# Last block's down products tile by tile, from weights kept whole in unread columns of the operand

## The chip, the cores and the metric

The kernel runs on the 8 cores of one Trainium2 chip. Each core computes one of the 8 sequences of the batch; the cores exchange nothing. The metric is the device time in microseconds of the slowest core. A core has TensorE (PE in the profile: matrix products), VectorE (DVE), ScalarE (ACT), GpSimd (POOL), and SyncE (SP), which issues most DMAs. Each engine works its own instructions in order and waits on semaphores.

## The reference, cut to what matters

One decoder layer on x (8 sequences of 4096 tokens, width 1024): attention and a gated MLP form `mix`, then three layer norms follow with a feed-forward part of inner width 2816 between the first two, and a gate between the last two. The change is in the last two lines.

```
x = _layernorm(ALPHA * x + mix, ln1_g[i], ln1_b[i])
a = _causal_dwconv(x @ w_ff_a[i], conv_w[i], conv_b[i])
ff = (jax.nn.gelu(a, approximate=False) * (x @ w_ff_b[i])) @ w_ff_down[i]
x = _layernorm(ALPHA * x + ff, ln2_g[i], ln2_b[i])
gate = jax.nn.sigmoid(x @ w_ple_gate[i] + b_ple_gate[i])
ple = gate * (p[i] @ w_ple_in[i])
x = _layernorm(ALPHA * x + ple, ln3_g[i], ln3_b[i])
```

## The kernel before

A core treats its 4096 tokens in 8 blocks of 512 (`w` = 0 to 7), and a block in four tiles of 128 tokens (`tt` = 0 to 3). The inner width is cut in NF = 22 pieces of 128 (`f`).

In each block an up loop runs over f: `up` (line 732) makes 16 products 128x512 of the block's transposed, normalised x with the weights `w_ff_a` and `w_ff_b` of piece f; ScalarE and VectorE form the convolution, the gelu and their product, `gT[:, f]` (line 1319). Between them, the gates (`gate`, line 706, 16 products) and `ple` (line 716, 4 products) of the block before are done. Then comes the down stage, `down` (line 743): y = gT^T w_down, summed over f in two PSUM banks per tile.

The weights come from a DRAM copy in bf16, `tape`, in chunks of 128x1024 (256 KB). For up and down they go through a ring of NR = 11 buffers, filled by `ring_load` on SP (line 1656); each waits until the chunk that was in its buffer is used up. The down stage runs over two pairs of tiles: pair 0 (tiles 0 and 1) goes over the 22 chunks, pair 1 (tiles 2 and 3) goes over them backwards from the 9 that are still in the ring and loads 13 again. A chunk serves four products: two tiles by two halves. So the two tiles of a pair end together.

Behind the down stage, tile by tile: `add2` (VectorE, line 1245) adds the sum to x and sums the row; `rstd` (GpSimd, lines 1432 to 1442) and `squares` (ScalarE, line 903) make mean and deviation; `affine` (VectorE, lines 1204 and 1207) normalises. TensorE transposes the tile (`transposes`, line 691), ScalarE copies it to the operand CC (`copy_T`, line 963), TensorE does the gate and the ple, then `gate_bias` (VectorE, 1254), `tanh` (ScalarE, 969), `gate_times` (VectorE, 1263), `add3` (VectorE, 1275), a third mean, squares, rstd and affine, and `store` (SP, line 1623). In blocks 0 to 6 this lies under the next block's up loop, and the transposition is a DMA (`turn`, line 1685). Only in block 7 nothing comes behind it, and TensorE transposes. There its order is written out by hand: the transposes, gates and ples of tiles 0 and 1 stand at fixed places among the products of pair 1, the rest stands behind.

CC, 128 x 8 x 4096 in bf16, holds the transposed operand of all blocks. Columns of block w are read last by the gates of that block, which run in the up loop of block w + 1.

Of the kernel before, what the change touches and what calls it, by code (L numbers as in the profile page):

```python
# [110 lines left out]
def build():  # L111
# [343 lines left out]
    def pe_program(pe):  # L455
# [305 lines left out]
        for w in range(NW):  # L761
# [37 lines left out]
            pe.wait_ge(s_cc, NF * (w + 1))
            pe.wait_ge(s_gt, NF * (w + 1))  # L800
            for f in range(NF):
                down(w, f, 1)
                if w == NW - 1:

                    if f == 9:
                        pe.wait_ge(s_x2, 4 * w + 2)
                        transposes(w, 0, 1, 6)
                    if f == 12:
                        gate(w, 0, 4)
                    if f == 13:  # L810
                        transposes(w, 1, 1, 6)
                    if f == 17:
                        pe.wait_ge(s_gb, 4 * w + 1)
                        ple(w, 0, 4)
                    if f == 20:
# [1 line left out]
                        gate(w, 1, 4)
        w = NW - 1
        pe.wait_ge(s_ct2, 2)
        transposes(w, 2, 1, 6)  # L820
        pe.wait_ge(s_gb, 4 * w + 2)
        ple(w, 1, 4)
        pe.wait_ge(s_x2, 4 * w + 4)
# [10 lines left out]
    def act_program(act):  # L834
# [178 lines left out]
        for tt in range(4):
            if tt == 2:
                squares(1, NW - 1, 2)
                squares(1, NW - 1, 3)
            copy_T(NW - 1, tt, s_tr2, s_ct2, 6)
            if tt:
                tanh(NW - 1, tt - 1)
                squares(2, NW - 1, tt - 1)  # L1020
        tanh(NW - 1, 3)
        squares(2, NW - 1, 3)


    def dve_program(dve):
# [255 lines left out]
        for w in range(NW):  # L1281
# [39 lines left out]
            add2(w, 0)  # L1321
            add2(w, 1)
            affine(1, w, 0)
            affine(1, w, 1)
# [498 lines left out]
```

## Time and profile before

| what | value |
|---|---|
| median of 3 runs | 1844.9 us (1840.71 to 1848.94) |
| profiled execution, its own time | 1839.99 us |
| its span on the slowest core (core 6) | 1838.3 us |
| spans of the other cores | 1816.5 to 1835.0 us |
| TensorE busy | 1677.0 us (91%) |
| VectorE busy | 1135.8 us (62%) |
| ScalarE busy | 848.4 us (46%) |
| GpSimd busy | 229.0 us (12%) |
| mean granted TensorE clock, core 6 | 0.969 |

The table is of one execution, recorded on its slowest core. Its own time is a little more than its span, and lies below the median of the three timed runs. A high busy share says which engine is the limit on average; the end of the program has to be read apart. In the timelines below a row is a start, a duration, the engine, the line, the operation, output and inputs, and a count; in brackets stands how long the engine had been idle before, and what ended that.

### The profile page before, as it was taken

What the parts mean: (1) busy time and instruction counts of PE and PEld (TensorE: products, weight loads), DVE (VectorE), ACT (ScalarE), POOL (GpSimd) and SP (SyncE); (2) the same over time, 40 slices, a digit from 0 to 9 for tenths busy, and PEclk for the clock granted to TensorE, in tenths of its full rate; (3) what the DMA queues carried; (4) which work ended last, traced back from release to release, by engine and by line L of the source; (5) the groups of instructions that cost most, each with busy time, mean ns of one, the idle gap of its engine ahead of it and who ended that gap; (6) DMA issues with size and microseconds to landing.
All of it is one profiled execution on the core that took longest, in us unless ns stands there. A gap on an engine that the chain in (4) does not pass through costs nothing.

```text
span 1838.3 us, 35815 instructions; the slowest of 8 cores (1816.5 to 1838.3 us)
## 1 busy us (share of the span) xinstructions
PE 1677.0 (91%) x11208; PEld 789.7 (43%) x11208; DVE 1135.8 (62%) x1502; ACT 848.4 (46%) x1537; POOL 229.0 (12%) x477
## 2 busy tenths in 40 slices
...
GB/s 268 113 139 129 139 154 146 127 167 134 157 171 190 161 137 163 243 218 165 285 160 203 257 184 221 221 214 215 209 229 220 185 249 207 173 285 144 149 149 46
DMA packets 255780, 336.55 MB, mean 183 GB/s; under 512 B 111600, under 2 KB 139504, under 8 KB 254128
## 3 DMA queue, kind: packets, MB, share of 16 engines
...
HBM read 321.43 MB, written 51.77 MB: 203 GB/s over the span
## 4 chain that ended last, share of the span: by engine, by line
PE 73%; DMA 7%; DVE 7%; issue 6%; ACT 4%; SPq 2%; POOL 1%; DVEq 0%; ACTq 0%; POOLq 0%
PE ps L732 29%; PE ps L743 15%; PE ps L658 6%; PE ps L706 5%; PE ps L477 5%; DMA tape<-wch 3%; PE ps L473 3%; PE ps L561 2%; PE ps L581 2%; PE ps L622 2%; PE ps L602 2%; PE ps L716 1%; DVE CC L1186 1%; DMA stage<-wz 1%; DMA ring<-tape 1%
## 5 line engine op out<-in xcount | busy, mean ns | idle before, releaser
L732 PE MATMUL ps<-CC,ring 128*128 128x512 bf16 x2816 | 629.3, 380 | 19.8 <-DVE gT L1319 9.2
L732 PEld LDWEIGHTS ps<-CC,ring 128*128 128x128 bf16 x2816 | 274.3, 98 | 361.0 <-issue 37.9
L743 PE MATMUL ps<-ring,gT 128*128 128x512 bf16 x1408 | 306.7, 379 | 0.8 <-DMA ring<-tape 0.7
L997 ACT ACTIVATE cacc<-cacc 128x512 f32<-128x512 f32 x176 | 110.9, 630 | 313.6 <-DVE cacc L1302 313.6
L743 PEld LDWEIGHTS ps<-ring,gT 128*128 128x128 bf16 x1408 | 137.4, 98 | 167.5 <-issue 3.4
L1299 DVE SCALAR_TENSOR_TENSOR cacc<-abuf,cwb,cacc 128x512 f32<-128x512 f32 x176 | 131.8, 749 | 110.7 <-ACT cacc L990 110.5
L903 ACT ACTIVATE junk<-x,mvr 128x1024 bf16<-128x1024 f32 x96 | 109.6, 1141 | 193.2 <-POOL mvr L1432 193.2
L1319 DVE TENSOR_TENSOR gT<-cacc,ps 128x512 bf16<-128x512 f32 x176 | 120.4, 684 | 72.4 <-ACT cacc L997 64.7
L928 ACT ACTIVATE PT<-ps 128x1024 bf16<-128x1024 f32 (+1 forms) x124 | 122.5, 1012 | 68.4 <-PE ps L561 67.8
L987 ACT COPY abuf<-ps 128x512 f32<-128x512 f32 x176 | 101.9, 579 | 98.7 <-PE ps L732 98.7
L1245 DVE SCALAR_TENSOR_TENSOR x<-x,ps 128x1024 f32<-128x1024 f32 x32 | 37.8, 1219 | 171.9 <-PE ps L743 171.9
L1302 DVE SCALAR_TENSOR_TENSOR cacc<-abuf,cwb,cacc 128x512 f32<-128x512 f32 x176 | 132.2, 751 | 18.8 <-DVE cacc L1299 0.5
L1204 DVE SCALAR_TENSOR_TENSOR x<-x,mvr,lnp_ln_g 128x1024 f32<-128x1024 f32 x96 | 122.9, 1280 | 30.8 <-POOL mvr L1442 30.8
L990 ACT ACTIVATE cacc<-ps,cwb 128x512 f32<-128x512 f32 x176 | 137.4, 780 | 0.0
L1432 POOL TENSOR_SCALAR mvr<-mvr 128x1 f32<-128x1 f32 x96 | 29.1, 303 | 868.4 <-DVE x L1275 384.2
L1207 DVE SCALAR_TENSOR_TENSOR x<-x,mvr,lnp_ln_b 128x1024 f32<-128x1024 f32 x96 | 123.3, 1284 | 10.2
L706 PE MATMUL ps<-wog,CC 128*128 128x512 bf16 x512 | 117.9, 384 | 2.3 <-ACT CC L963 2.3
L658 PE MATMUL ps<-wog,CC 128*128 128x512 bf16 x512 | 118.2, 382 | 0.8 <-DMA wog<-tape 0.8
L561 PE MATMUL ps<-CC,KT 64*128 64x128 bf16 x1368 | 77.1, 238 | 18.2 <-ACT PT16b L928 7.7
...
L706 PEld LDWEIGHTS ps<-wog,CC 128*128 128x128 bf16 x512 | 50.6, 99 | 64.7 <-issue 6.0
L658 PEld LDWEIGHTS ps<-wog,CC 128*128 128x128 bf16 x512 | 49.6, 98 | 62.9 <-issue 4.7
...
## 6 DMA issues: line engine op xcount, KB each, us to landing
ring<-tape SPq DMA_DIRECT2D x632, 256.0 KB, 3.9
wog<-tape SPq DMA_DIRECT2D x112, 256.0 KB, 5.6
tape<-wch POOLq DMA_DIRECT2D x84, 256.0 KB, 5.5
...
```

Of the source, the lines that this page charges most:

```text
L561: ins = pe.matmul(ps[:, 2 * (q % 2) + hh, 128 * i:128 * (i + 1)], lhsT=KT[po:po + 64, hp, b[0]], rhs=queries(CC[po:po + 64, hp, :], g["d"] ...
L658: ins = pe.matmul(ps[:, bank + hf, :], lhsT=CC[:, k, 128 * i:128 * (i + 1)], rhs=wog[k][:, 512 * hf:512 * (hf + 1)], start=(k == 0), stop= ...
L706: ins = pe.matmul(ps[:, bank + hf, :], lhsT=CC[:, k, 128 * i:128 * (i + 1)], rhs=wog[k][:, 512 * hf:512 * (hf + 1)], start=(k == 0), stop= ...
L732: ins = pe.matmul(ps[:, 2 * half + f % 2, :], lhsT=ring[m % NR][:, 128 * kc:128 * (kc + 1)], rhs=CC[:, kc, 512 * w:512 * (w + 1)], start=( ...
L743: ins = pe.matmul(ps[:, down_bank(tt) + hf, :], lhsT=gT[:, f, 128 * tt:128 * (tt + 1)], rhs=ring[m % NR][:, 512 * hf:512 * (hf + 1)], star ...
L928: act.activation(out=p_tile(q), in_=ps[:, 2 * (q % 2):2 * (q % 2) + 2, 0:128 * len(g["blk"])].rearrange("p a (b c) -> p a b c", c=128), fu ...
L990: act.activation(out=cacc[aj][:], in_=ps[:, f % 2, :], func=AF.Identity, scale=cw[:, 2 * NF + f:2 * NF + f + 1], bias=cb[:, f:f + 1]).then ...
L1204: n = ch.up(dve.scalar_tensor_tensor(out=x1[:, tt, :], in0=x1[:, tt, :], scalar=mvr[:, ln, tt, 0:1], in1=lnp["ln%d_g" % (ln + 1)][:], op0= ...
L1207: dve.scalar_tensor_tensor(out=x1[:, tt, :], in0=x1[:, tt, :], scalar=mvr[:, ln, tt, 2:3], in1=lnp["ln%d_b" % (ln + 1)][:], op0=ALU.mult, ...
L1299: k = ch.up(dve.scalar_tensor_tensor(out=cacc[aj][:], in0=abuf[aj][:, 1:513], scalar=cw[:, NF + f:NF + f + 1], in1=cacc[aj][:], op0=ALU.mu ...
L1302: dve.scalar_tensor_tensor(out=cacc[aj][:], in0=abuf[aj][:, 0:512], scalar=cw[:, f:f + 1], in1=cacc[aj][:], op0=ALU.mult, op1=ALU.add).the ...
L1319: dve.tensor_tensor(out=gT[:, f, :], in0=cacc[aj][:], in1=ps[:, 2 + f % 2, :], op=ALU.mult).then_inc(s_gt, 1)
```

## The change

The last block doesn't take its down weights from the ring. All 22 chunks are loaded in the first 11 steps of block 7's up loop, two per step, into columns 0 to 3071 of CC (`last_down`), those of blocks 0 to 5; the ring ends with the up chunks (`RING_END`). With all weights there, the down products of block 7 run tile by tile (`down_tile`): 44 for tile 0, then 44 for tile 1, and so on. The transposes, gates and ples have new places among them, and ScalarE, VectorE and GpSimd have a new order for the block's end. `squares` of tiles 0 and 1 of block 7 no longer stand ahead of the copies.

```diff
+    RING_END = NCU * (NW - 1) + 44
+
+    def last_down(f):
+
+        return CC[:, f % 8, 1024 * (f // 8):1024 * (f // 8 + 1)]
...
+        def down_tile(tt, f):
+
+            w = NW - 1
+            if tt == 0:
+                pe.wait_ge(s_gt, NF * w + f + 1)
+            for hf in range(2):
+                ins = pe.matmul(ps[:, down_bank(tt) + hf, :], lhsT=gT[:, f, 128 * tt:128 * (tt + 1)],
+                                rhs=last_down(f)[:, 512 * hf:512 * (hf + 1)], start=(f == 0), stop=(f == NF - 1))
+            if f == NF - 1:
+                ins.then_inc(s_dn, 1)
...
+            if w == NW - 1:
+                break
             for f in range(NF):
                 down(w, f, 0)
...
+        w = NW - 1
+        pe.wait_ge(s_wdl, 16 * NF)
+        for tt in range(4):
+            if tt == 2:
+                pe.wait_ge(s_cc, NF * NW)
+                pe.wait_ge(s_gt, NF * NW)
+            for f in range(NF):
+                down_tile(tt, f)
+                if tt >= 1 and f == 18:
+                    if tt >= 2:
+                        pe.wait_ge(s_gb, 4 * w + tt - 1)
+                    transposes(w, tt - 1, 1, 4)
+                if tt >= 2 and f == 2:
+                    gate(w, tt - 2, 4)
+                if tt >= 2 and f == 5:
...
+                    ple(w, tt - 2, 6)
+        pe.wait_ge(s_x2, 4 * w + 3)
         gate(w, 2, 0)
-        ple(w, 2, 2)
-        pe.wait_ge(s_ct2, 3)
-        transposes(w, 3, 1, 6)
         pe.wait_ge(s_gm, 4 * w + 2)
-        gate(w, 3, 4)
+        ple(w, 2, 6)
+        transposes(w, 3, 1, 4)
+        gate(w, 3, 2)
         pe.wait_ge(s_gb, 4 * w + 3)
         ple(w, 3, 0)
...
+        squares(1, w, 0)
+        copy_T(w, 0, s_tr2, s_ct2, 4)
+        squares(1, w, 1)
+        tanh(w, 0)
+        copy_T(w, 1, s_tr2, s_ct2, 4)
+        squares(1, w, 2)
+        squares(2, w, 0)
+        tanh(w, 1)
+        copy_T(w, 2, s_tr2, s_ct2, 4)
+        squares(1, w, 3)
+        squares(2, w, 1)
+        tanh(w, 2)
+        copy_T(w, 3, s_tr2, s_ct2, 4)
+        squares(2, w, 2)
+        tanh(w, 3)
+        squares(2, w, 3)
...
+        add2(w, 0)
+        affine(1, w, 0)
+        add2(w, 1)
+        affine(1, w, 1)
         gate_bias(w, 0, 4)
-        gate_times(w, 0, 4)
+        add2(w, 2)
+        gate_times(w, 0, 6)
         add3(w, 0)
-        add2(w, 2)
-        add2(w, 3)
         affine(1, w, 2)
         gate_bias(w, 1, 4)
+        affine(2, w, 0)
+        add2(w, 3)
+        gate_times(w, 1, 6)
+        add3(w, 1)
         affine(1, w, 3)
...
-        rstd(1, NW - 1, 0)
-        rstd(1, NW - 1, 1)
+        for tt in range(3):
+            rstd(1, NW - 1, tt)
         rstd(2, NW - 1, 0)
-        rstd(1, NW - 1, 2)
         rstd(1, NW - 1, 3)
...
+                if w == NW - 1 and f < NF // 2:
+                    if f == 0:
+                        sp.wait_ge(s_gp, 4 * (NW - 2))
+                    for c in (2 * f, 2 * f + 1):
+                        sp.dma_start(out=last_down(c), in_=tape[52 + c]).then_inc(s_wdl, 16)
```

The rows below are orders of instructions, without times. On TensorE, before, around the last group of down products: ring chunk 4 is the last, and behind it stand the transposes of tile 2 and the ple of tile 1.

```order
L706 MATMUL ps<-wog6_163,CC_43 128x512
L706 MATMUL ps<-wog7_164,CC_43 128x512
L743 MATMUL ps<-ring4_173,gT_167 128x512 x4
L691 MATMUL ps<-identf_44,x1_1_156 128x128 x8
L716 MATMUL ps<-wple0_165,pT_sb_168 128x512
L716 MATMUL ps<-wple1_166,pT_sb_168 128x512
L716 MATMUL ps<-wple0_165,pT_sb_168 128x512
L716 MATMUL ps<-wple1_166,pT_sb_168 128x512
```

Now, the same place: tile 3's products from f = 3 to the last, with the ple of tile 1 and the transposes of tile 2 among them (CC as the input beside gT holds the down weights).

```order
L763 MATMUL ps<-CC_43,gT_167 128x512 x6
L723 MATMUL ps<-wple0_165,pT_sb_168 128x512
L723 MATMUL ps<-wple1_166,pT_sb_168 128x512
L723 MATMUL ps<-wple0_165,pT_sb_168 128x512
L723 MATMUL ps<-wple1_166,pT_sb_168 128x512
L763 MATMUL ps<-CC_43,gT_167 128x512 x26
L698 MATMUL ps<-identf_44,x1_1_156 128x128 x8
L763 MATMUL ps<-CC_43,gT_167 128x512 x6
```

The transposes of tile 2 have moved from behind the last down product to 6 products ahead of it, and so has the ple of tile 1.

On VectorE, before, the program's end (gtmp0 is the gate's buffer of tiles 0 and 2, gtmp1 that of tiles 1 and 3; lnp_ln3 marks the third norm):

```order
L1263 SCALAR_TENSOR_TENSOR gtmp1_154<-gtmp1_154,ps 128x1024
L1275 SCALAR_TENSOR_TENSOR x1_1_156,mvr_49<-x1_1_156,gtmp1_154 128x1024
L1254 TENSOR_TENSOR gtmp0_153<-ps,lnp_b_ple_gate_152 128x1024
L1204 SCALAR_TENSOR_TENSOR x1_1_156<-x1_1_156,mvr_49,lnp_ln3_g_150 128x1024
L1207 SCALAR_TENSOR_TENSOR x1_1_156<-x1_1_156,mvr_49,lnp_ln3_b_151 128x1024
L1263 SCALAR_TENSOR_TENSOR gtmp0_153<-gtmp0_153,ps 128x1024
L1275 SCALAR_TENSOR_TENSOR x1_1_156,mvr_49<-x1_1_156,gtmp0_153 128x1024
L1254 TENSOR_TENSOR gtmp1_154<-ps,lnp_b_ple_gate_152 128x1024
L1204 SCALAR_TENSOR_TENSOR x1_1_156<-x1_1_156,mvr_49,lnp_ln3_g_150 128x1024
L1207 SCALAR_TENSOR_TENSOR x1_1_156<-x1_1_156,mvr_49,lnp_ln3_b_151 128x1024
L1263 SCALAR_TENSOR_TENSOR gtmp1_154<-gtmp1_154,ps 128x1024
L1275 SCALAR_TENSOR_TENSOR x1_1_156,mvr_49<-x1_1_156,gtmp1_154 128x1024
```

And now, from the gate_bias of tile 2 to the end:

```order
L1281 TENSOR_TENSOR gtmp0_153<-ps,lnp_b_ple_gate_152 128x1024
L1231 SCALAR_TENSOR_TENSOR x1_1_156<-x1_1_156,mvr_49,lnp_ln3_g_150 128x1024
L1234 SCALAR_TENSOR_TENSOR x1_1_156<-x1_1_156,mvr_49,lnp_ln3_b_151 128x1024
L1290 SCALAR_TENSOR_TENSOR gtmp0_153<-gtmp0_153,ps 128x1024
L1302 SCALAR_TENSOR_TENSOR x1_1_156,mvr_49<-x1_1_156,gtmp0_153 128x1024
L1281 TENSOR_TENSOR gtmp1_154<-ps,lnp_b_ple_gate_152 128x1024
L1290 SCALAR_TENSOR_TENSOR gtmp1_154<-gtmp1_154,ps 128x1024
L1302 SCALAR_TENSOR_TENSOR x1_1_156,mvr_49<-x1_1_156,gtmp1_154 128x1024
L1231 SCALAR_TENSOR_TENSOR x1_1_156<-x1_1_156,mvr_49,lnp_ln3_g_150 128x1024
L1234 SCALAR_TENSOR_TENSOR x1_1_156<-x1_1_156,mvr_49,lnp_ln3_b_151 128x1024
```

The last norm of tile 2 (an affine pair with lnp_ln3) has moved from ahead of tile 3's gate_times to behind its add3.

On SP, now, steps 3 and 4 of block 7's up loop, with the new loads between ring loads and transposing DMAs:

```order
L1687 DMA ring9_178<-tape 128x1024
L1687 DMA ring10_179<-tape 128x1024
L1728 DMA CC_43<-tape 128x1024 x2
L1716 DMA_TRANSPOSE CC_43<-xb0_180 128x8x128
L1687 DMA ring0_169<-tape 128x1024
L1687 DMA ring1_170<-tape 128x1024
L1728 DMA CC_43<-tape 128x1024 x2
L1716 DMA_TRANSPOSE CC_43<-xb1_181 128x8x128
```

Before, the two rows of L1728 are not there, and the rest stands in the same order.

## Rows read from the trace of the kernel before

**Rows 1.** The page: span, costliest groups (one line), DMA totals.

```profile
span 1838.3 us, 35815 instructions; the slowest of 8 cores (1816.5 to 1838.3 us)
...
DMA packets 255780, 336.55 MB, mean 183 GB/s; under 512 B 111600, under 2 KB 139504, under 8 KB 254128
...
HBM read 321.43 MB, written 51.77 MB: 203 GB/s over the span
...
L743 PE MATMUL ps<-ring,gT 128*128 128x512 bf16 x1408 | 306.7, 379 | 0.8 <-DMA ring<-tape 0.7
```

**Rows 2.** Windows: length, busy time by engine (instructions), clock, DMA share, GB/s.

```profile
1640.00:1655.00 15.00, 13.80 (x64) 6.09 (x63) 4.56 (x7) 3.17 (x8) 0.22 (x1) 1.00 1.07 339
1650.00:1699.00 49.00, 49.00 (x228) 22.22 (x227) 38.11 (x46) 29.17 (x62) 4.06 (x11) 1.00 0.54 165
1747.30:1795.00 47.70, 47.67 (x229) 22.47 (x227) 14.28 (x17) 8.48 (x13) 3.84 (x9) 1.00 0.45 142
1795.00:1838.30 43.30, 15.44 (x60) 7.54 (x60) 27.93 (x28) 10.97 (x15) 5.73 (x15) 0.71 0.12 49
```

**Rows 3.** Timeline of TensorE, block 7's down stage and end.

```profile
1747.30 27.79 PE L743 MATMUL ps<-ring,gT 128*128 128x512 bf16 x128
1774.93 1.04 PE L691 MATMUL ps<-identf,x 128*128 128x128 f32 x8
1775.80 2.75 PE L743 MATMUL ps<-ring,gT 128*128 128x512 bf16 x12
...
1793.94 1.03 PE L743 MATMUL ps<-ring,gT 128*128 128x512 bf16 x4
1801.76 1.94 PE L691 MATMUL ps<-identf,x 128*128 128x128 f32 x8 [6.80 <-DVE x L1207]
1803.50 1.91 PE L716 MATMUL ps<-wple,pT_sb 128*128 128x512 bf16 x4
...
1813.51 5.16 PE L706 MATMUL ps<-wog,CC 128*128 128x512 bf16 x16 [2.34 <-ACT CC L963]
```

**Rows 4.** Timeline of TensorE on core 0, the last gate.

```profile
1810.10 3.61 PE L706 MATMUL ps<-wog,CC 128*128 128x512 bf16 x16 [3.04 <-ACT CC L963]
```

**Rows 5.** Timeline of VectorE, from the last gT to the end.

```profile
1750.97 0.69 DVE L1319 TENSOR_TENSOR gT<-cacc,ps 128x512 bf16<-128x512 f32 x1 [0.89 <-ACT cacc L997]
1766.28 1.22 DVE L1245 SCALAR_TENSOR_TENSOR x<-x,ps 128x1024 f32<-128x1024 f32 x1 [14.62 <-PE ps L743]
...
1770.47 1.29 DVE L1204 SCALAR_TENSOR_TENSOR x<-x,mvr,lnp_ln_g 128x1024 f32<-128x1024 f32 x1 [1.82 <-POOL mvr L1442]
...
1824.44 1.21 DVE L1263 SCALAR_TENSOR_TENSOR gtmp<-gtmp,ps 128x1024 f32<-128x1024 f32 x1
...
1830.13 1.28 DVE L1204 SCALAR_TENSOR_TENSOR x<-x,mvr,lnp_ln_g 128x1024 f32<-128x1024 f32 x1 [2.93 <-POOL mvr L1442]
1831.53 1.28 DVE L1207 SCALAR_TENSOR_TENSOR x<-x,mvr,lnp_ln_b 128x1024 f32<-128x1024 f32 x1
```

**Rows 6.** Timeline of GpSimd and ScalarE, block 7's norms, a copy and a tanh.

```profile
1769.45 0.19 POOL L1439 TENSOR_SCALAR mvr<-mvr 128x1 f32<-128x1 f32 x1 [1.54 <-ACT junk L903]
...
1772.10 1.10 POOL L1439 TENSOR_SCALAR mvr<-mvr 128x1 f32<-128x1 f32 x1 [1.54 <-ACT junk L903]
...
1803.80 1.01 ACT L963 CAST CC<-ps 128x1024 bf16<-128x1024 f32 x1 [3.39 <-PE ps L691]
...
1804.71 1.06 ACT L969 ACTIVATE gtmp<-gtmp 128x1024 f32<-128x1024 f32 x1
```

**Rows 7.** Timeline of SP and TensorE, block 7's first steps.

```profile
1666.02 1.24 SPq L1685 DMA_TRANSPOSE CC<-xb  x1
...
1684.36 3.62 PE L706 MATMUL ps<-wog,CC 128*128 128x512 bf16 x16
```

**Rows 8.** SP's waits (total, times, longest) and DMA issues, 1640 to 1750.

```profile
SPq L1655 <- PE ps L732: 40.4, 21, 4.8
...
ring<-tape SPq DMA_DIRECT2D x58, 256.0 KB, 2.8
```

More of the change, by code:

```diff
@@ L282, in build @@
     s_cast = sem("normalised_cast")
+    s_wdl = sem("last_down_in")
     s_xt = [sem("normalised_transposed%d" % i) for i in range(2)]
@@ L802, in pe_program @@
                 down(w, f, 1)
-                if w == NW - 1:
-                    if f == 9:
-                        pe.wait_ge(s_x2, 4 * w + 2)
[L807 to L815, printed above, removed]
-                        pe.wait_ge(s_gm, 4 * w + 1)
[L817 to L823, printed above, removed]
+        w = NW - 1
[13 more added lines that the diff above has]
+                if tt >= 2 and f == 5:
+                    if tt == 2:
+                        pe.wait_ge(s_x2, 4 * w + 2)
+                    else:
+                        pe.wait_ge(s_gm, 4 * w + 1)
+                    ple(w, tt - 2, 6)
+        pe.wait_ge(s_x2, 4 * w + 3)
         gate(w, 2, 0)
-        ple(w, 2, 2)
-        pe.wait_ge(s_ct2, 3)
-        transposes(w, 3, 1, 6)
         pe.wait_ge(s_gm, 4 * w + 2)
-        gate(w, 3, 4)
+        ple(w, 2, 6)
+        transposes(w, 3, 1, 4)
+        gate(w, 3, 2)
         pe.wait_ge(s_gb, 4 * w + 3)
@@ L1007, in act_program @@
                     cast_x(0, w + 1, WO.index(f - 3))
-            squares(1, w, 0)
-            squares(1, w, 1)
             if w < NW - 1:
+                squares(1, w, 0)
+                squares(1, w, 1)
                 cast_x(1, w, 0)
                 cast_x(1, w, 1)
[L1013 to L1022, printed above, removed]
+        w = NW - 1
+        squares(1, w, 0)
+        copy_T(w, 0, s_tr2, s_ct2, 4)
+        squares(1, w, 1)
+        tanh(w, 0)
[11 more added lines that the diff above has]
+        squares(2, w, 3)
     def dve_program(dve):
```

22 lines of the change are left out of this document (10 added, 12 removed).

## The prediction

> **What bounds the kernel now.** I read the windows first [rows 1, 2]. Up to the end of block 7's up loop TensorE has no gap to give away: from 1650 to 1699 us it is busy all 49 of 49 us at the full clock. The products of the last down stage also run without a hole, 47.67 of 47.70 us. The hole is behind them: from 1795 to 1838.3, 43.3 us, TensorE is busy for 15.44 and VectorE for 27.93. So the end of the program is a chain, not a full engine. The timeline of TensorE [rows 3] shows where it starts: the last group of down products starts at 1793.94, then nothing for 6.80 us, until VectorE has normalised tile 2. VectorE [rows 5] shows why all four tiles are late together: it stands still for 14.62 us until the sum of tile 0 is there (1766.28), because a ring chunk serves two tiles and both finish at once; tiles 2 and 3 finish together at the very end, and their two normalisations, two gates and three last layer norms lie one after another on VectorE, ScalarE and GpSimd behind the last product.
>
> **The change, part by part.** All times are on core 6's trace of before; the changed stage begins at 1747.30, as now.
>
> Unit prices. 128 down products take 1774.93 - 1747.30 = 27.63 us, 0.216 each [rows 3]. A tile's down stage is 44 of them, 9.50 us. A gate is 16, 3.45; a ple is 4, 0.86; eight transposes take 1775.80 - 1774.93 = 0.87 [rows 3]. add2 to the first affine of the same tile (sum on VectorE, mean, squares on ScalarE, rstd) is 1770.47 - 1766.28 = 4.19, the affine pair 1832.81 - 1830.13 = 2.68 [rows 5].
>
> TensorE's stretch. Before it holds 176 products, 2 transposes, 2 gates, 1 ple: 38.0 + 1.7 + 6.9 + 0.9 = 47.5, ending at 1794.8. After it holds one more group of transposes and one more ple: 49.2, ending at 1796.5. This is a cost of 1.7 us before the last product, if nothing stalls. I checked each wait in it:
> - Product f of tile 0 needs gT f. The last gT starts at 1750.97 and takes 0.69 [rows 5]; tile 0 comes to it at 1747.3 + 42 x 0.216 = 1756.4. Slack 4.7.
> - Tile 0 ends at 1756.8, add2(0) starts 0.4 later (now 1766.28 behind 1747.3 + 86 x 0.216 [rows 3, 5]), its affine is over at 1757.2 + 4.19 + 2.68 = 1764.1; the transposes of tile 0 come at 1765.0. Slack 0.9, the smallest but one.
> - gate(0) at 1768.5 needs the copy of the transposes (1.01 [rows 6]) over at 1767.2. Slack 1.3; gate(1) at 1783.1 has the same.
> - transposes(1) at 1779.7 need gate_bias(0), over at 1775.5; transposes(2) at 1794.4 need gate_bias(1). VectorE reaches that through add2(2) 1782.2, gate_times(0), add3(0) and affine1(2) 1786.4 to 1789.1, so it is over at 1790.3. Slack 4.
> - gate(2) right behind the last product needs copy(2), over at 1796.5: 0.2 lost.
>
> The tail after. From the last product at 1796.5: add2(3) starts 1796.9; VectorE then does gate_times(1) and add3(1) under the statistics, affine1(3) runs 1801.1 to 1803.8. TensorE does gate(2) and ple(2) meanwhile, until 1801.2, idles 2.7, and transposes tile 3 at 1804.0 (1.04, the row at 1774.93 [rows 3]). ScalarE is in tanh(2) until 1806.0 (gate_bias(2) 1803.7, then 1.06 [rows 6]); it copies 1806.0 to 1807.0. gate(3) starts 1807.3. Its price depends on the clock. At 2.4 GHz it is 3.61 (core 0, behind a gap of 3.04 [rows 4]); core 6 paid 5.16 behind a gap of 2.34 [rows 3], a part of it at 1.2 GHz; wholly at 1.2 GHz it is twice 16 x 0.216, 6.9. I take 5.16, the row that it is nearest to; ends 3.6 and 6.9. It is over at 1812.45. gate_bias(3) 1812.6 to 1813.8, tanh to 1815.0, gate_times(3) at 1815.2. Behind a gate_times of the last tile stands the same chain as now, 1838.3 - 1824.44 = 13.86 [rows 1, 5]; the affine2(2) that now sits in it takes 2.6 of the 3.0 us in which VectorE waits for tile 3's statistics. End: 1829.1.
>
> So the tail shrinks from 43.5 to 32.6 (10.9 less) and the stretch ahead of it grows by 1.7: -9.2. The gain comes from tile 2: its add2, affine, gate and the transposes ahead of it then lie under tile 3's products, and one tile is left behind the last product instead of two.
>
> Loads. 22 pieces of 256 KB are issued by SP in steps f 0 to 10 of block 7, two behind the two ring loads of each step; 35 ring loads of the stage behind go away. Ahead of them stands a wait for block 5's gates, long past. Behind them on SP's queue stand the next ring loads, the two transposing DMAs at f 3 and 4 (issued at 1666.02 and later [rows 7]) and the stores. Priced: in 49 us the core now moves 165 GB/s [rows 2]; 22 x 0.262 MB / 49 us = 118 more makes 283. From 1640 to 1655 the same kind of load ran at 339 GB/s [rows 2]. A ring load is issued 11 loads ahead of its use, some 24 us at two loads per step of 49/11 = 4.5 us, and lands in 2.8 [rows 8], so a backlog up to 20 us costs TensorE nothing; the transposed tile is wanted by the gate at 1684.36 [rows 7], 18 us later. SP spends 0.3 to 0.5 us on an issue, and waited 40.4 us for TensorE in this stretch [rows 8]. I cost the loads at 0, ends -0.5 (the ring wait in stages like this is 0.7 in all [rows 1]) and +3. The down weights have landed some 45 us before their use. That the copy lies in columns of CC and not in the ring changes nothing in shape: both are 128x512 operands.
>
> The trace has 339 GB/s over 15 us from loads of 256 KB [rows 2]. The Trainium skill, DMA: Bandwidth & Descriptors, section Anatomy of one DMA, prices a DMA at about 2.0 us plus bytes over 436 GB/s, which would be 2.6 us a piece; by that, read as one after another, 44 loads would take 114 us, not 49, and the change would lose (this is weighed as a rival below).
>
> The profiled execution took 1839.99 us, 1.7 more than its span, and lies under the median of 1844.9 shown. In its own time the sum gives 1830.8; carried to the median, 1844.9 - 9.2 = **1835.7 us**.
>
> **Rivals.**
> 1. The last gate runs wholly at 1.2 GHz. For it: TensorE has two gaps of 2.7 and 2.3 us with only transposes between. Against: on core 0 a gate behind a gap of 3.04 ran at the full clock [rows 4]. Price 6.9 - 5.16 = 1.7: gain 7.5, 1837.4 us. The eight transposes at 1801.76 took 1.94 and the ple behind them 1.91 at the low level [rows 3]. The Trainium skill, TensorE: Matmul & The Clock Gate, section Part 4: PE-mode transpose, says that transposes do not bring the array up to the full clock; by that this rival is what happens. These rows don't tell it apart, since the ple, no transpose, was slow as well.
> 2. The last gate runs wholly at 2.4 GHz: 1.5 less, gain 10.8, 1834.1 us.
> 3. The wait moves elsewhere. The order on VectorE is strict: add2(3) stands ahead of gate_times(1), and gate_bias(2) behind affine1(3). If one of the small slacks breaks (0.9 at transposes(0), 0.2 at gate(2), 0.4 at affine2(2)), or the loads cost 3 us in the up loop, the gain shrinks to 2 to 6: about 1841 us. Against: each duration in these steps varies by under 0.1 us over the tiles, except a GpSimd step that took 0.19 once and 1.10 the next time [rows 6].
> 4. Slower: the loads starve the ring. Place: f 0 to 10 of block 7, TensorE waiting for ring chunks, which it does not do now. Steps 0 to 10 must move 13.9 MB (283 x 49). It costs nothing down to 13.9 MB / (49 + 20) = 201 GB/s; the kernel loses the whole gain at 13.9 / (49 + 20 + 9.2) = 178 GB/s, and at 160 it would be 87 us: +18 - 9.2, 1853.5 us. For it: the mean over the span is 183 to 203 GB/s [rows 1]. Against: that mean is demand, not a limit, and 339 was seen [rows 2]. The reading of 2.6 us a piece is the extreme of this rival.
> 5. A larger gain, 12 or more (1832): timed runs have a median 5 us above the profiled one, and if part of that is ring waits in the last down stage, they go.
>
> **How the numbers follow.** Forecast (gain 8 to 10.5) 0.46; rival 1 0.17; rival 2 0.13; rival 3 0.12; rival 4 0.06; rival 5 0.06. Half a per cent, about what a measurement of this kernel can tell from no change, is 9.2 us, which is just the forecast. So its chance is split, 0.25 faster and 0.21 same. Faster: 0.25 + 0.13 + 0.06 = 0.44. Same: 0.21 + 0.17 + 0.12 = 0.50. Slower 0.06. Range: the forecast's own is 1834 to 1837; with rivals 1, 2, 3 and 5 and a median that moved by 4 us between runs of before, 1828 to 1844.
>
> **What would show it.** Right: the first add2 of the last block about 9.5 us earlier, with four add2 rows some 10 to 15 us apart instead of two pairs; TensorE without a gap from the start of the down products to about 49 us on; a tail of 32 to 33 us behind the last product, with the last gate at 3.6 to 6.9. Wrong: waits of TensorE on ring or CC loads in block 7; a gap ahead of transposes(0) or gate(2); the stage's start moved against the before by more than the spread of a core; a tail of more than 36 us.

## The result, and the profile after

The changed kernel runs in 0.9967 of the time before, 95% interval 0.9954 to 0.9981; medians 1838.9 us against 1843.2 us, 12 runs each. In microseconds the ratio is 6.1 less, from 3.5 to 8.5. The forecast was 9.2 less (0.9950), outside that interval by a little. The median lies in the stated range of 1828 to 1844, which is wide enough to hold almost no gain too, and above 1834 to 1837, the forecast's own part of it. The direction and the mechanism held, the size was taken too large. (Executions in which all cores of one die had a lower clock are left out of the ratio.)

The profiled execution took 1839.14 us, its slowest core is now core 7. Spans of different cores can't be compared stage by stage from the start of the program, so I measure each stage from its own first instruction. From the first down product of block 7 to the end of the span all 8 cores took 91.0 to 91.1 us before, and 83.5 to 84.4 now. The up loop of block 7 (first up product to first down product) took 98.1 to 99.2 before and 98.1 to 100.4 now. That spread is not the loads: on all 8 cores, before and now, the last 88 products of the loop start 78.5 to 78.6 us after its first, behind a gap of 3.0 us that VectorE's gT ends. They take 19.7 to 20.84 us before and 19.7 to 22.05 now, where 88 x 0.216 is 19.0, so what differs from core to core is the clock behind that gap.

The windows, with the same columns as [rows 2] (length, busy time and instructions of TensorE, its weight loads, VectorE, ScalarE, GpSimd, then granted clock, DMA share, GB/s): eleven steps of the up loop, the down products, and what stands behind the last one.

```profile
1655.50:1704.50 49.00, 49.00 (x229) 22.21 (x228) 38.11 (x46) 29.09 (x62) 4.07 (x11) 1.00 0.84 261
1752.90:1802.10 49.20, 49.20 (x241) 23.73 (x239) 21.36 (x23) 11.88 (x17) 5.41 (x12) 1.00 0.03 11
1802.10:1837.10 35.00, 12.72 (x49) 5.35 (x48) 20.87 (x21) 7.97 (x11) 6.28 (x12) 0.74 0.11 45
```

TensorE is busy through all of the loads' stretch, at 261 GB/s instead of 165, and through all 49.2 us of the down products. The part behind it is 35.0 us instead of 43.3.

TensorE's timeline (start, duration, engine, line, operation, count; L763 is the new down product, L698 the transposes, L713 the gate):

```profile
1752.88 17.86 PE L763 MATMUL ps<-CC,gT 128*128 128x512 bf16 x82
1770.58 1.04 PE L698 MATMUL ps<-identf,x 128*128 128x128 f32 x8
...
1800.82 1.46 PE L763 MATMUL ps<-CC,gT 128*128 128x512 bf16 x6
1802.34 3.61 PE L713 MATMUL ps<-wog,CC 128*128 128x512 bf16 x16
1805.79 1.03 PE L723 MATMUL ps<-wple,pT_sb 128*128 128x512 bf16 x4
1810.14 1.06 PE L698 MATMUL ps<-identf,x 128*128 128x128 f32 x8 [3.33 <-DVE x L1234]
1813.43 6.13 PE L713 MATMUL ps<-wog,CC 128*128 128x512 bf16 x16 [2.22 <-ACT CC L983]
```

Against [rows 3]: the gaps behind the last product are 3.33 and 2.22 where they were 6.80 and 2.34, and the last gate is at 6.13 us instead of 5.16 (3.61 on the other seven cores before). VectorE, against [rows 5] (L1272 is add2, L1231 and L1234 the affine, L1290 gate_times, L1302 add3):

```profile
1762.79 1.22 DVE L1272 SCALAR_TENSOR_TENSOR x<-x,ps 128x1024 f32<-128x1024 f32 x1 [5.55 <-PE ps L763]
...
1773.16 1.22 DVE L1272 SCALAR_TENSOR_TENSOR x<-x,ps 128x1024 f32<-128x1024 f32 x1 [3.51 <-PE ps L763]
...
1787.85 1.22 DVE L1272 SCALAR_TENSOR_TENSOR x<-x,ps 128x1024 f32<-128x1024 f32 x1 [6.72 <-PE ps L763]
...
1802.53 1.22 DVE L1272 SCALAR_TENSOR_TENSOR x<-x,ps 128x1024 f32<-128x1024 f32 x1 [3.50 <-PE ps L763]
...
1805.21 1.23 DVE L1302 SCALAR_TENSOR_TENSOR x<-x,gtmp 128x1024 f32<-128x1024 f32 x1 [0.31 <-DVE gtmp L1290]
...
1807.31 1.28 DVE L1231 SCALAR_TENSOR_TENSOR x<-x,mvr,lnp_ln_g 128x1024 f32<-128x1024 f32 x1 [0.87 <-POOL mvr L1474]
...
1822.29 1.22 DVE L1290 SCALAR_TENSOR_TENSOR gtmp<-gtmp,ps 128x1024 f32<-128x1024 f32 x1 [1.32 <-ACT gtmp L989]
1823.82 1.23 DVE L1302 SCALAR_TENSOR_TENSOR x<-x,gtmp 128x1024 f32<-128x1024 f32 x1 [0.31 <-DVE gtmp L1290]
...
1824.97 1.28 DVE L1231 SCALAR_TENSOR_TENSOR x<-x,mvr,lnp_ln_g 128x1024 f32<-128x1024 f32 x1
1826.36 1.28 DVE L1234 SCALAR_TENSOR_TENSOR x<-x,mvr,lnp_ln_b 128x1024 f32<-128x1024 f32 x1
1828.87 1.28 DVE L1231 SCALAR_TENSOR_TENSOR x<-x,mvr,lnp_ln_g 128x1024 f32<-128x1024 f32 x1 [1.22 <-POOL mvr L1474]
```

The four sums stand 10.4, 14.7 and 14.7 us apart, as the order says, and only the last one has anything long behind it. But the affine behind the last add2 starts 1807.31 - 1802.53 = 4.78 later, not 4.19, and the last affine starts 1828.87 - 1823.82 = 5.05 behind its add3, where it was 1830.13 - 1825.97 = 4.16 before (its add3 started 1.53 behind the gate_times of [rows 5]). GpSimd shows what came between (L1464 the mean, L1471 the variance, both one element per partition):

```profile
1803.92 0.22 POOL L1464 TENSOR_SCALAR mvr<-mvr 128x1 f32<-128x1 f32 x1 [7.86 <-DVE x L1272]
1805.69 0.79 POOL L1471 TENSOR_SCALAR mvr<-mvr 128x1 f32<-128x1 f32 x1 [1.54 <-ACT junk L923]
...
1816.56 0.22 POOL L1464 TENSOR_SCALAR mvr<-mvr 128x1 f32<-128x1 f32 x1 [5.80 <-DVE x L1302]
...
1825.21 1.11 POOL L1464 TENSOR_SCALAR mvr<-mvr 128x1 f32<-128x1 f32 x1 [5.99 <-DVE x L1302]
1827.87 0.19 POOL L1471 TENSOR_SCALAR mvr<-mvr 128x1 f32<-128x1 f32 x1 [1.54 <-ACT junk L923]
```

The same step takes 0.22 or 1.11, and 0.79 where it is 0.19 elsewhere. The long ones end when VectorE's instruction ends: 1806.48 beside add3(1), which began at 1805.21 and took 1.23; 1826.32 beside the first half of affine2(2), which ran from 1824.97 to 1826.25.

All ten traces of this case, on all 8 cores, bear this out for GpSimd's steps of this form (TENSOR_SCALAR on mvr, 128x1), sorted by what VectorE was doing when the step began:

| VectorE at the step's start | steps | duration in us |
|---|---|---|
| nothing | 6117 | 0.19 to 0.23 |
| an instruction that reads PSUM (gT, adds of a sum, gate_bias, gate_times) | 4109 | 0.19 to 0.23 |
| an affine (two tiles from SBUF) | 3176 | 0.62 to 1.15 |
| add3 (two tiles from SBUF) | 128 | 0.79 to 0.80 |

Every one of the 3304 in the last two rows ended 0.05 to 0.08 us behind VectorE's instruction. Beside the convolution's steps, which also read two SBUF tiles, 1520 of 1576 ended 0.07 to 0.21 behind VectorE's; the other 56 had begun within 0.01 us of it and took 0.23. The 238 that remain began beside masks in the attention and took 0.23 to 0.54, all to within 0.1 us behind VectorE's end.

### The profile page after: what moved, and what is told of

Read it like the earlier page. It is cut to its first block, busy times and chain, and to the rows that moved or that the text cites. A ratio compares the mean times of both kernels' runs of the same rounds, so it can differ in the third digit from the quotient of the medians.

```text
span 1837.1 us, 35701 instructions; the slowest of 8 cores (1816.0 to 1837.1 us)
## 1 busy us (share of the span) xinstructions
PE 1678.8 (91%) x11208; PEld 790.5 (43%) x11208; DVE 1135.7 (62%) x1502; ACT 848.3 (46%) x1537; POOL 230.6 (13%) x477
## 4 chain that ended last, share of the span: by engine, by line
PE 70%; DMA 10%; DVE 6%; issue 6%; ACT 5%; SPq 2%; POOL 1%; DVEq 0%; ACTq 0%; POOLq 0%
PE ps L739 29%; PE ps L750 12%; PE ps L665 6%; PE ps L713 6%; DMA tape<-wch 5%; PE ps L484 3%; PE ps L568 2%; PE ps L763 2%; PE ps L480 2%; PE ps L588 2%; PE ps L629 2%; PE ps L609 1%; PE ps L723 1%; DMA ring<-tape 1%; DVE CC L1213 1%
## 5 line engine op out<-in xcount | busy, mean ns | idle before, releaser
L750 PE MATMUL ps<-ring,gT 128*128 128x512 bf16 x1232 | 267.5, 379 | 1.7 <-DMA ring<-tape 1.7
L750 PEld LDWEIGHTS ps<-ring,gT 128*128 128x128 bf16 x1232 | 120.3, 98 | 147.9 <-issue 4.0
L1272 DVE SCALAR_TENSOR_TENSOR x<-x,ps 128x1024 f32<-128x1024 f32 x32 | 38.0, 1219 | 173.5 <-PE ps L750 154.2
L1231 DVE SCALAR_TENSOR_TENSOR x<-x,mvr,lnp_ln_g 128x1024 f32<-128x1024 f32 x96 | 122.8, 1280 | 28.7 <-POOL mvr L1474 28.7
L1464 POOL TENSOR_SCALAR mvr<-mvr 128x1 f32<-128x1 f32 x96 | 30.0, 313 | 855.6 <-DVE x L1302 359.1
L1234 DVE SCALAR_TENSOR_TENSOR x<-x,mvr,lnp_ln_b 128x1024 f32<-128x1024 f32 x96 | 123.3, 1284 | 10.1
L713 PE MATMUL ps<-wog,CC 128*128 128x512 bf16 x512 | 118.2, 385 | 2.3 <-ACT CC L983 2.2
L713 PEld LDWEIGHTS ps<-wog,CC 128*128 128x128 bf16 x512 | 50.7, 99 | 64.7 <-issue 6.2
```

The costliest lines, as they stand in the source:

```text
L713: ins = pe.matmul(ps[:, bank + hf, :], lhsT=CC[:, k, 128 * i:128 * (i + 1)], rhs=wog[k][:, 512 * hf:512 * (hf + 1)], start=(k == 0), stop= ...
L750: ins = pe.matmul(ps[:, down_bank(tt) + hf, :], lhsT=gT[:, f, 128 * tt:128 * (tt + 1)], rhs=ring[m % NR][:, 512 * hf:512 * (hf + 1)], star ...
L1231: n = ch.up(dve.scalar_tensor_tensor(out=x1[:, tt, :], in0=x1[:, tt, :], scalar=mvr[:, ln, tt, 0:1], in1=lnp["ln%d_g" % (ln + 1)][:], op0= ...
L1234: dve.scalar_tensor_tensor(out=x1[:, tt, :], in0=x1[:, tt, :], scalar=mvr[:, ln, tt, 2:3], in1=lnp["ln%d_b" % (ln + 1)][:], op0=ALU.mult, ...
```

## The experiments

Theory A, formed from this profile: the loads are free; the missing 2.5 us of the tail are (a) 1.0 from the clock at the last gate and (b) 0.6 + 0.9 from GpSimd's small steps, held up by VectorE instructions that read two operands from SBUF. (The tail took 35.0 where 32.6 was forecast.) Rivals: the loads take part of the gain back; the last gate is slow for another cause; GpSimd's steps are long at random.

The stage of each kernel, over its 8 cores (microseconds; from the start of the down products to the end of the span; the gate is the last one):

| kernel | up loop of block 7 | down products to end | last gate | time against before |
|---|---|---|---|---|
| before | 98.1 to 99.2 | 91.0 to 91.1 | 3.61, one core 5.16 | 1 |
| after | 98.1 to 100.4 | 83.5 to 84.4 | 5.42 to 6.27 | 0.9967 [0.9954, 0.9981] |
| cc_pairs | 98.1 to 99.5 | 91.0 to 91.1 | 3.61, one core 5.30 | 0.9996 [0.9982, 1.0010] |
| warm | 98.0 to 100.5 | 81.7 | 3.61 | 0.9943 [0.9926, 0.9961] |
| warm_first | 98.0 to 99.2 | 81.7 to 83.4 | 5.30, two cores 3.61 | one run |
| warm_second | 98.1 to 99.2 | 81.7 to 82.8 | 3.6, one core 4.04 | one run |
| aff_early | 98.0 to 99.2 | 83.8 to 84.4 | 5.51 to 6.03 | one run |
| reordered | 98.0 to 99.2 | 82.9 to 83.9 | 5.48 to 6.50 | 0.9954 [0.9928, 0.9981] |
| reordered_warm | 98.0 to 99.2 | 82.5 to 82.6 | 3.61 | 0.9934 [0.9914, 0.9954] |
| more_traffic | 99.2 to 105.1 | 83.3 to 84.6 | 5.18 to 6.52 | 0.9985 [0.9966, 1.0003] |

The ratios are each against runs of before made along with that kernel. Those of warm and reordered overlap with that of the change, and reordered_warm's touches it, so what a variant brings or costs against the change is read from the stage, of one execution on 8 cores.

### The loads alone: cc_pairs

```diff
--- before.py
+++ cc_pairs.py
@@ down
-            ring_wait(pe, m)
+            if w < NW - 1:
+                ring_wait(pe, m)
+            elif pair == 0 and j == 0:
+                pe.wait_ge(s_wdl, 16 * NF)
...
-                                    rhs=ring[m % NR][:, 512 * hf:512 * (hf + 1)], start=(j == 0), stop=(j == NF - 1))
+                                    rhs=(ring[m % NR] if w < NW - 1 else last_down(f))[:, 512 * hf:512 * (hf + 1)],
```

and the loads on SP as in the change.

> One part of the change alone: the 22 down weights of block 7 are loaded into CC in steps 0 to 10 and the ring ends with the up chunks, but the products run in the pair order of before, with the end's order of before. Theory A (the loads cost nothing, all of the gain is in the order of the end): up loop of block 7 99.2 us from its first product to the first down product, as in before and after; from the first down product to the end of the span 91.0, as before; time within 0.2% of before. Rival B (the loads take back a part of the gain, which is why the measured gain of about 6 us is less than the forecast 9.2): the up loop longer by 1 to 3 us, time above before by that. Rival C (the ring loads of the last stage cost something in before): faster than before by 2 us or more.

Measured: 0.9996 (0.9982 to 1.0010), and the stage 91.0 to 91.1 on every core. The timeline of TensorE on its slowest core (core 1) shows the hole of before again, digit by digit:

```profile
1800.88 1.03 PE L753 MATMUL ps<-CC,gT 128*128 128x512 bf16 x4
1808.70 1.94 PE L698 MATMUL ps<-identf,x 128*128 128x128 f32 x8 [6.80 <-DVE x L1218]
...
1820.45 3.61 PE L713 MATMUL ps<-wog,CC 128*128 128x512 bf16 x16 [1.68 <-ACT CC L974]
```

So in the stage the loads neither cost nor bring anything, and the ring loads that go away brought nothing either (rival C here, rival 5 of the prediction); the timed runs alone would still allow 3.3 us less. The up loop is at 99.5 on one core (core 7), whose first 32 up products took 8.55 us and not 7.07: it entered the loop with the clock low, behind a ring wait of 1.5 us in block 6. All of the gain in the stage is in the order of the end. What the weights in CC do is to make that order possible.

### Keeping TensorE busy ahead of the last gate: warm

```diff
         ple(w, 2, 6)
+        pe.wait_ge(s_x2, 4 * w + 4)
+        keep_busy(13)
         transposes(w, 3, 1, 4)
+        keep_busy(8)
         gate(w, 3, 2)
```

`keep_busy(n)` issues n products of gT with a chunk of CC into a bank that the gate overwrites; the wait ahead of it is for add2(3), which reads that bank.

> The changed kernel with TensorE kept busy in its two last gaps: 13 extra products 128x512 into an unread bank between ple(2) and transposes(3), 8 between transposes(3) and gate(3), nothing reads them. Theory A (the last gate took 5.4 to 6.3 us because the clock was at 1.2 GHz behind the gaps): gate(3) takes 3.6 us, starts within 0.3 us of where it did, first down product to end 84.2 - 2.5 = 81.7 on core 7's count. Rival (the gate is slow for another cause, such as its operand's banks or the wait for the copy): it stays at 5.4 to 6.3, and the end is the same or later by what the extra products delay.

Measured: the gate takes 3.61 on all 8 cores and the stage is 81.7 on all 8, as theory A has it; the time is 0.9943 (0.9926 to 0.9961) of before. TensorE on the slowest core (core 4), L771 being the extra products:

```profile
1807.57 2.97 PE L771 MATMUL ps<-CC,gT 128*128 128x512 bf16 x13
1811.06 1.06 PE L698 MATMUL ps<-identf,x 128*128 128x128 f32 x8 [0.52 <-DVE x L1242]
1811.96 1.89 PE L771 MATMUL ps<-CC,gT 128*128 128x512 bf16 x8
1814.35 3.61 PE L713 MATMUL ps<-wog,CC 128*128 128x512 bf16 x16 [0.50 <-ACT CC L991]
```

The gate starts 60.5 us behind the first down product in both kernels (1813.43 - 1752.88 in the changed one), so the extra products held nothing up, and the whole difference of 2.5 us on core 7's count is the clock. The timed gain over the change (0.9967 against 0.9943) is not clear of the noise.

### Which of the two gaps: warm_first and warm_second

The same kernel with keep_busy(13) alone, and with keep_busy(8) alone.

> The changed kernel with the 13 extra products between ple(2) and transposes(3) alone, the second gap of 2.2 us left open. Theory A (the clock falls for what TensorE did over both gaps together, so closing the longer one is enough): gate(3) at 3.6 us as with both closed, first down product to end 81.7. Rival (each gap lowers it): gate(3) between 4 and 6, end between 82 and 84.

> The changed kernel with the 8 extra products between transposes(3) and gate(3) alone, the first gap of 3.3 us left open. Theory A: the clock has fallen in or right behind the first gap, on some cores already for the transposes, and comes back only after some time at work: gate(3) 4.0 to 5.5 us, and the extra products, run at 1.2 GHz, hold it back by up to 1.5 us; first down product to end 83 to 85. Rival (the second gap is what lowers it): gate(3) at 3.6, end 81.7.

With the first gap closed alone, the gate took 5.30 on six cores and 3.61 on two: the slow one on core 7, the fast one on core 1.

```profile
1813.68 5.30 PE L713 MATMUL ps<-wog,CC 128*128 128x512 bf16 x16 [2.23 <-ACT CC L991]
```

```profile
1783.92 3.61 PE L713 MATMUL ps<-wog,CC 128*128 128x512 bf16 x16 [2.23 <-ACT CC L991]
```

Theory A as I wrote it for this run (the longer gap is enough) is wrong: a gap of 2.2 us behind one microsecond of transposes is, on six of eight cores, enough to lose 1.7 us. Why a gap of this length does it on six of eight cores here, and gaps of 1.65 to 3.04 on one of eight in before, isn't shown.

With the second gap closed alone, the extra products take the slow part themselves and the gate is at 3.6 on seven cores; the stage is then 82.6 to 82.8 on six cores and 81.7 on two. Theory A missed here too: it had the gate at 4.0 to 5.5 and the stage at 83 to 85. Its mechanism is there, with a smaller price: on six cores the extra products ran at the low clock and held the gate back by 0.6 to 1.0 us (up to 1.5 was expected), and on five the transposes ahead of them were slow already, 1.51 to 1.94 us. The rival had the gate right and the end only on two cores. On its slowest core (core 7):

```profile
1812.59 1.06 PE L698 MATMUL ps<-identf,x 128*128 128x128 f32 x8 [3.32 <-DVE x L1242]
1813.49 3.19 PE L771 MATMUL ps<-CC,gT 128*128 128x512 bf16 x8
1816.48 4.04 PE L713 MATMUL ps<-wog,CC 128*128 128x512 bf16 x16
```

Eight products in 3.19 instead of 1.89 us run at 1.2 GHz for the most part, and the first of the gate too. So both gaps count, and only both closed give 81.7 everywhere.

### GpSimd beside VectorE: aff_early and reordered

aff_early puts affine2(2) between gate_bias(3) and gate_times(3):

```diff
         gate_bias(w, 3, 2)
+        affine(2, w, 2)
         gate_times(w, 3, 0)
         add3(w, 3)
-        affine(2, w, 2)
         affine(2, w, 3)
```

> The changed kernel with affine2(2) ahead of gate_times(3) instead of behind add3(3). Theory A (GpSimd's 128x1 mean took 1.11 instead of 0.22 us because VectorE's affine, which reads two operands from SBUF, ran at the time): the last mean takes 0.2 and the last affine starts 4.16 behind add3(3) instead of 5.05 (0.9 less), while gate_times(3) comes 1.3 later; first down product to end 84.2 + 0.4 = 84.6. Rival (the GpSimd step is long at random): a long one stays at the same place or appears at any other, and the last affine starts 5.05 behind add3(3).

The stage is 83.8 to 84.4, with gates of 5.51 to 6.03. With nearly the same gate, 6.03 against 6.13, it is 84.4 against 84.2, so the net is a small loss, where 0.4 was expected. The parts are as theory A has them. (The single run took 1829.6 us; as the stage is no shorter than in the change, that comes from ahead of block 7's end, and nothing is read from it.) On its slowest core (core 2), GpSimd's last mean and VectorE's add3(3) and last affine:

```profile
1817.05 0.21 POOL L1464 TENSOR_SCALAR mvr<-mvr 128x1 f32<-128x1 f32 x1 [7.01 <-DVE x L1302]
```

```profile
1815.65 1.23 DVE L1302 SCALAR_TENSOR_TENSOR x<-x,gtmp 128x1024 f32<-128x1024 f32 x1 [0.32 <-DVE gtmp L1290]
...
1819.81 1.28 DVE L1231 SCALAR_TENSOR_TENSOR x<-x,mvr,lnp_ln_g 128x1024 f32<-128x1024 f32 x1 [2.93 <-POOL mvr L1474]
```

The mean is at 0.21, and 1819.81 - 1815.65 = 4.16 is the distance of before. The 0.9 us that this saves is given back, since affine2(2) now stands ahead of gate_times(3) on VectorE, which starts 3.73 behind gate_bias(3) instead of 2.55.

reordered attacks both places without that: add3(1) behind affine1(3) and gate_bias(2), affine2(1) behind add3(2), and the mean of the last norm on VectorE (on ScalarE, squares of tile 1's third norm goes behind the copy of tile 3):

```diff
         gate_times(w, 1, 6)
-        add3(w, 1)
         affine(1, w, 3)
         gate_bias(w, 2, 0)
-        affine(2, w, 1)
+        add3(w, 1)
         gate_times(w, 2, 6)
         add3(w, 2)
+        affine(2, w, 1)
         gate_bias(w, 3, 2)
         gate_times(w, 3, 0)
         add3(w, 3)
+        dve.wait_ge(s_x3, 4 * w + 4)
+        dve.tensor_scalar(out=mvr[:, 2, 3, 0:1], in0=mvr[:, 2, 3, 3:4], scalar1=-1.0 / D, scalar2=None,
+                          op0=ALU.mult).then_inc(s_nm[2], 1)
         affine(2, w, 2)
```

> The changed kernel with add3(1) behind affine1(3) and gate_bias(2), affine2(1) behind add3(2), squares of the third norm of tile 1 behind the copy of tile 3, and the last mean (third norm, tile 3) on VectorE instead of GpSimd. Theory A (GpSimd's small steps are held up while VectorE works on two operands from SBUF: 0.6 us at the second norm of tile 3, 0.9 at its last norm): affine1(3) starts 4.2 instead of 4.78 behind add2(3), the last affine 4.0 instead of 5.05 behind add3(3); first down product to end 84.2 - 1.6 = 82.6 where the gate takes 6.1, 82.0 where it takes 5.4. Rival (the GpSimd steps are long at random): the end stays at 83.5 to 84.4.

0.6 of the 1.6 us came. Core 2, GpSimd's variance of the second norm of tile 3, and of the last norm:

```profile
1805.50 0.19 POOL L1475 TENSOR_SCALAR mvr<-mvr 128x1 f32<-128x1 f32 x1 [1.54 <-ACT junk L923]
...
1825.43 1.15 POOL L1475 TENSOR_SCALAR mvr<-mvr 128x1 f32<-128x1 f32 x1 [6.69 <-ACT junk L923]
```

and VectorE around them:

```profile
1802.35 1.22 DVE L1272 SCALAR_TENSOR_TENSOR x<-x,ps 128x1024 f32<-128x1024 f32 x1 [3.52 <-PE ps L763]
...
1806.52 1.28 DVE L1231 SCALAR_TENSOR_TENSOR x<-x,mvr,lnp_ln_g 128x1024 f32<-128x1024 f32 x1 [1.81 <-POOL mvr L1478]
...
1822.39 1.22 DVE L1302 SCALAR_TENSOR_TENSOR x<-x,gtmp 128x1024 f32<-128x1024 f32 x1 [0.32 <-DVE gtmp L1290]
...
1825.24 1.28 DVE L1234 SCALAR_TENSOR_TENSOR x<-x,mvr,lnp_ln_b 128x1024 f32<-128x1024 f32 x1
1827.38 1.28 DVE L1231 SCALAR_TENSOR_TENSOR x<-x,mvr,lnp_ln_g 128x1024 f32<-128x1024 f32 x1 [0.85 <-POOL mvr L1478]
```

With no add3 beside it the first variance takes 0.19 and the affine starts 4.17 behind add2(3): the 0.6 is there (with a gate of nearly the same length, 5.48 against 5.45, the stage is 82.9 against 83.5). At the end the mean is out of the way. But the late mean of the change had also carried the variance past affine2(2), to 1827.87, which is 4.05 behind add3(3). Now it starts 3.04 behind add3(3), at 1825.43, and falls into the second half of affine2(2), 1825.24 to 1826.52. It is over at 1826.58, so the last affine starts 4.99 behind add3, where I expected 4.0. The wait moved by one instruction. That is a miss of my expectation, and one that could be read in advance: in aff_early the variance stands 1818.80 - 1815.65 = 3.15 behind add3(3), and affine2(2)'s second half, when it follows add3(3), lies from 2.5 to 3.8 behind it (1826.36 to 1827.64 against 1823.82). It is strong evidence for the mechanism: the step is long where a VectorE instruction with two SBUF operands runs, wherever that is put.

### Both together: reordered_warm

> The reordering and the extra products together. Theory A (the two costs add): first down product to end 81.7 - 1.6 = 80.1 on every core, 10.9 less than before the change; time 0.6% under before. Rival (with the gate early, gate_bias(3) waits for VectorE, which is now fuller: affine2(1) stands ahead of it): 81.0 or more.

The stage is 82.5 on all cores, 0.8 longer than in warm. The rival came in. VectorE's rows on the slowest core (core 6), while the gate, started at 1815.06, is over at 1818.7:

```profile
1817.70 1.28 DVE L1239 SCALAR_TENSOR_TENSOR x<-x,mvr,lnp_ln_g 128x1024 f32<-128x1024 f32 x1 [0.86 <-POOL mvr L1486]
1819.10 1.28 DVE L1242 SCALAR_TENSOR_TENSOR x<-x,mvr,lnp_ln_b 128x1024 f32<-128x1024 f32 x1
1820.30 1.22 DVE L1289 TENSOR_TENSOR gtmp<-ps,lnp_b_ple_gate 128x1024 f32<-128x1024 f32 x1
```

affine2(1) keeps VectorE until 1820.3, and gate_bias(3) could have begun near 1818.8. With the fast gate VectorE is the bound, and the wait of 1.45 us for affine2(1) costs more than the 0.6 that the reordering saves ahead of the gate. The time, 0.9934 (0.9914 to 0.9954), can't be told from warm's; by the stage, warm is the shortest of all, 9.3 us under before.

### How much room the loads had: more_traffic

```diff
                     for c in (2 * f, 2 * f + 1):
                         sp.dma_start(out=last_down(c), in_=tape[52 + c]).then_inc(s_wdl, 16)
+                        sp.dma_start(out=qkscr[c // 16, c // 2 % 8][256 * (c % 2):256 * (c % 2 + 1), :].rearrange("(p b) t -> p (b t)", b=2),
+                                     in_=tape[52 + c]).then_inc(s_more, 16)
```

> The changed kernel with 22 more DMAs of 256 KB among the loads, each copying the same chunk within DRAM, so that steps 0 to 10 of block 7 read twice and write once more what the change added. Theory A (a backlog up to 20 us is hidden by the ring's lead of 11 chunks, and the stretch had room to about 339 GB/s): up loop of block 7 still 99.2 us, or up to 3 us more; DMA share in it near 1. Rival (the loads of the change were already at the edge): TensorE waits for ring chunks, up loop longer by 10 us or more.

The up loop is 99.2 on one core and 100.3 to 105.1 on the others; the stage behind it is as in after. On its slowest core (core 5), the waits of TensorE (in total, times, longest) and the window of the loads:

```profile
PE ps L740 <- DMA ring<-tape: 8.3, 3, 4.1
```

```profile
1659.00:1708.00 49.00, 48.78 (x227) 22.14 (x228) 37.91 (x49) 28.66 (x61) 4.29 (x12) 1.00 1.02 257
```

The DMA share is full at 257 GB/s, and a ring load lands in 10.1 us at the median instead of 3.8. So the mechanism of rival 4 exists: with a second helping of traffic the backlog outlasts the ring's lead and TensorE waits, though not in the first eleven steps, where the lead still holds (48.78 of 49): on the 8 cores the first ring wait comes 64 to 74 us after the loop's start. One core waited before that, 0.68 us for a transposing DMA. It cost 0 to 6 us: three cores stayed within theory A's 3, none reached the rival's 10. My figure of 339 GB/s as the room was too kind for copies within DRAM. For the change itself the share was 0.84 and the wait none. The changed kernel's landings, 1645 to 1755, are longer than [rows 8]:

```profile
ring<-tape SPq DMA_DIRECT2D x45, 256.0 KB, 3.8
CC<-tape SPq DMA_DIRECT2D x22, 256.0 KB, 4.1
...
CC<-xb SPq DMA_TRANSPOSE x3, 5.9
```

## Why the prediction came out as it did

- **TensorE's stretch, +1.7.** Right: 1752.88 to the end of the last down product at 1802.1 is 49.2, without a gap. All the slacks of 0.9 and more held, and gate(2) waited the 0.2 that were written. (The opening sentence, that TensorE has no gap up to the end of the up loop, is not right: [rows 2] end at 1699, and the 3.0 us gap near the loop's end was there before. Nothing in the sum used it. The first add2 came 9.1 us earlier, which is what the sum's own 1766.28 - 1757.2 gives, and not the 9.5 of the sign.)
- **Loads at 0.** Right: cc_pairs. The rate was forecast at 283 GB/s and is 261, the landing went from 2.8 to 3.8 us. The other reading, one piece of 256 KB after another at 2.6 us each, is out: 261 GB/s for 49 us are 12.8 MB, 48 pieces' worth, and that pace would have moved 19. TensorE waited for no ring chunk in this loop.
- **The tail, 32.6 us.** This step failed in size: it is 35.0. Three of its terms were too small.
  - *add2(3) to the first affine, taken at 4.19.* It measured 4.78. I read the price from tile 0 of before, where VectorE stood still while GpSimd's variance ran (0.19 at 1769.45); in the new order add3(1) runs there, and GpSimd's variance waited for it, 0.79 instead of 0.19. (0.6)
  - *The last gate, taken at 5.16 between 3.6 and 6.9.* It measured 5.42 to 6.27 on eight cores, 6.13 on the slowest. The bounds were right, the choice of the nearest row was low: that row had 9.4 us of unbroken work ahead of its gap of 2.34, here one microsecond of transposes stands between gaps of 3.33 and 2.22. (On three cores the clock had fallen by then: the transposes took 1.68 to 1.82 us, and the gate behind them 5.42 to 5.49.) warm prices the whole term at 2.5. (1.0)
  - *The chain behind gate_times(3), taken unchanged at 13.86.* It is 1837.1 - 1822.29 = 14.81. I wrote that affine2(2) fits into VectorE's wait, and it does; but it holds up GpSimd's mean, 1.11 instead of 0.22, on which that wait ends. aff_early and reordered show it. (0.9)

  Together 2.5, and 32.6 + 2.5 is 35.1, the measured 35.0 within rounding. With it the sum is -6.7; the stage says -6.8 on the slowest cores (-6.6 to -7.6 over all eight), the times -6.1 (3.5 to 8.5). The clock at the gate was priced, though too low; that a VectorE instruction lengthens a GpSimd step stood in no term of the sum.
- **Rival 1** (the gate wholly at 1.2 GHz) came near without being reached: its 1.7 us would have been a gate of 6.9. Its total of 7.5 us less lies nearer to the measured 6.1 than the forecast does, but for a cause that gave 1.0 and not 1.7. **Rival 2** (the gate wholly at 2.4 GHz) came on no core; warm shows that the end would then be at 81.7. **Rival 3** (the wait moves elsewhere) had the right kind of cause, the GpSimd step that took 0.19 once and 1.10 the next time [rows 6], and I put it aside as a scatter. In the same trace its long one, 1772.10 to 1773.20, ends with VectorE's affine: it starts at 1770.47 [rows 5], and its second half is over at 1773.15 (the row below this list). That was readable in advance, and worth 1.5 us of the 9.2.
- **Rival 5** (a gain of 12 or more, from ring waits in the timed runs of before) is out by the time of cc_pairs, of which at most 3.3 us less is left open. **Rival 4** is out for the change; more_traffic, with twice the pieces, has its waits, so where they begin lies between the two.

VectorE in the kernel before, the second half of tile 0's affine:

```profile
1771.87 1.28 DVE L1207 SCALAR_TENSOR_TENSOR x<-x,mvr,lnp_ln_b 128x1024 f32<-128x1024 f32 x1
```

The Trainium skill, SBUF — State Buffer, section Who interferes with whom, has a VectorE instruction with two SBUF inputs contend with a GpSimd instruction that reads SBUF, and calls the port pair that they share an exclusive lock. The rows agree: 1.11 and 1.15 beside affines, 0.79 beside add3, which read two tiles in SBUF, and 0.22 at 1803.92, while gate_times, which reads one operand from PSUM, ran:

```profile
1803.68 1.22 DVE L1290 SCALAR_TENSOR_TENSOR gtmp<-gtmp,ps 128x1024 f32<-128x1024 f32 x1
```
